# Cutting each projection chain in two, with other TensorE work placed between the halves

## The diff under test

`proj` is split into `proj_part` for matmuls 0 to 7 and 8 to 15 of a chain. In the retention stage the small operations of a step are handed to `proj` and are issued between the halves instead of ahead of the chain. In the attention stage `a0` keeps the first half, a new thunk `a0b` holds the second, and `dC` now stands between them; a tile has one more thunk for `merge` to place. No arithmetic is added or dropped.

```diff
@@ -423,15 +423,20 @@
 
         zi = [0]
 
-        def proj(t, g, c0, c1):
+        def proj_part(t, g, c0, c1, i, k0, k1):
+            wb = wbuf[g % 2]
+            for kc in range(k0, k1):
+                MM(zps[i][:, c0:c1], xgT[:, kc, t * 128:(t + 1) * 128], wb[:, kc, c0:c1], kc == 0, kc == 15,
+                   [("wbuf", g % 2, kc // 4), "R1", ("R1k", kc)], [("zps", i)], kc == 15)
+
+        def proj(t, g, c0, c1, mid=None):
             i = zi[0] % 2
             zi[0] += 1
-            ps = zps[i]
-            wb = wbuf[g % 2]
-            for kc in range(16):
-                MM(ps[:, c0:c1], xgT[:, kc, t * 128:(t + 1) * 128], wb[:, kc, c0:c1], kc == 0, kc == 15,
-                   [("wbuf", g % 2, kc // 4), "R1", ("R1k", kc)], [("zps", i)], kc == 15)
-            return ps, ("zps", i)
+            proj_part(t, g, c0, c1, i, 0, 8)
+            if mid is not None:
+                mid()
+            proj_part(t, g, c0, c1, i, 8, 16)
+            return zps[i], ("zps", i)
 
         def finalize(o_ap, o_key, sg_ap, sg_key, gain_ap, gain_key, fchunk, ot_idx):
             fc, fk = fcols(3)
@@ -476,7 +481,7 @@
                 G = 4 if own else 2
                 if j == 0:
                     stats(t)
-                ps, pk = proj(t, g, c0, 512)
+                ps, pk = proj(t, g, c0, 512, mid=lambda: small_ops(t))
                 if own and g3 is not None:
                     ps3, pk3 = proj(t, g3, 0, 512)
                 z = zs[t % 2]
@@ -562,7 +567,7 @@
                     ACT(mixedT[:, h, (t - 8) * 128:(t - 7) * 128], tps[:, hl * 128:(hl + 1) * 128], AF.Copy,
                         [("tps", 0), "cst"], [("mixT", h)], scale=C("retgn", h, h + 1))
 
-            for s_ in range(16 + 5):
+            def small_ops(s_):
                 if 8 <= s_ - 5 < 16:
                     rEe(s_ - 5)
                 if 8 <= s_ - 4 < 16:
@@ -571,8 +576,12 @@
                     rD1(s_ - 3)
                 if 0 <= s_ - 2 < 16:
                     rC(s_ - 2)
+
+            for s_ in range(16 + 5):
                 if s_ < 16:
                     rA(s_)
+                else:
+                    small_ops(s_)
 
         for j in (range(nj) if stage >= 1 else []):
             ret_pair(j)
@@ -599,7 +608,15 @@
                 def a0():
                     if t == 0:
                         ensure_loaded(g)
-                    st[t] = proj(t, g, c0, 512 if own else 384)
+                    i = zi[0] % 2
+                    zi[0] += 1
+                    st[("zi", t)] = i
+                    proj_part(t, g, c0, 512 if own else 384, i, 0, 8)
+
+                def a0b():
+                    i = st[("zi", t)]
+                    proj_part(t, g, c0, 512 if own else 384, i, 8, 16)
+                    st[t] = (zps[i], ("zps", i))
 
                 def a1():
                     ps, pk = st[t]
@@ -632,7 +649,7 @@
                     if own:
                         RECIP(sge[:, 0:128], sge[:, 0:128], ["sge"], ["sge"])
                         TT(dsg[bs][:, t - 8, :], zb_[:, 384:512], sge[:, 0:128], ALU.mult, [zk, "sge"], [("dsg", bs, t - 8)])
-                return [a0, a1, a2, a3, a4] if own else [a0, a1, a2, a3]
+                return [a0, a0b, a1, a2, a3, a4] if own else [a0, a0b, a1, a2, a3]
 
             def dC(t):
                 own = t >= 8
```

## The computation

```python
u = rmsnorm(h, attn_norm)
z = u @ w_in                                   # 2048 -> 7168 columns
rq, rk, rv, rg, dq, dk, dv, dg = split(z)
ro = retention(rope(rq), rope(rk) * RET_DK ** -0.5, rv)   # state carried over the sequence
ro = rmsnorm(ro, ret_gn) * silu(rg)
do = diff_attention(rmsnorm(dq), rmsnorm(dk), dv, lam)    # softmax pair, subtracted
do = rmsnorm(do, diff_subln) * (1 - lam_init) * silu(dg)
h = h + concat([ro, do]) @ w_out
gate = sigmoid(rmsnorm(h, ple_norm) @ w_ple_gate)
h = h + gate * (p @ w_ple_proj)
```

## Where the time went without the edit

| What | Value |
|---|---|
| Time before | 1919.05 us, median of 2 runs (1917.02 to 1921.08) |
| Profiled execution: time, span of the slowest core | 1919.43 us, 1917.9 us |
| TensorE matmuls (PE) | 1434.3 us busy, 75% of the span, 7419 instructions |
| ScalarE (ACT) | 669.2 us, 35% |
| VectorE (DVE) | 578.6 us, 30% |
| GpSimd (POOL) | 336.3 us, 18% |
| Chain matmuls of the two changed stages (`zps<-wbuf,xgT`) | 742.9 us busy, 3328 of them; TensorE idle before them 109.6 us |
| Attention matmuls (`pO<-Vaug,PT`) | 228.5 us busy, 1728 of them; idle before them 89.1 us |
| Transposes `tps<-identb,qkn` and `tps<-identb,mtok` | idle before them 91.4 and 108.9 us |

### One profiled run, no edit

One profiled execution on the slowest core, in us unless ns is written; L12 is line 12 of the kernel. 1 busy time (PEld: TensorE's weight loads), 2 busy tenths in 40 slices (PEclk: granted clock), 3 DMA queues, 4 the chain that ended last, 5 costly groups with the idle time before them and its releaser, 6 DMA issues.

```text
span 1917.9 us, 24541 instructions; the slowest of 8 cores (1894.6 to 1917.9 us)
## 1 busy us (share of the span) xinstructions
PE 1434.3 (75%) x7419; PEld 693.9 (36%) x7419; DVE 578.6 (30%) x1653; ACT 669.2 (35%) x1738; POOL 336.3 (18%) x511
## 2 busy tenths in 40 slices
PE   0277567883968677887887878878878787994898
PEld 0133233431434433533434334334343333442443
DVE  1124412253124233233332332333223311214233
ACT  1343323232233433444444344434444342014211
POOL 1122234322332111111111111111111100110100
PEclk9988779896879887888888878878778756996899
DMA  9952060302402300303003011030030002783471
GB/s 275 279 168 78 22 88 1 45 1 28 61 5 41 44 1 3 42 1 44 1 1 45 1 17 28 1 45 1 1 45 1 1 1 42 140 154 71 83 154 72
DMA packets 61249, 102.22 MB, mean 53 GB/s; under 512 B 3008, under 2 KB 48064, under 8 KB 56768
## 3 DMA queue, kind: packets, MB, share of 16 engines
q0 software_dynamic: 47008, 47.72, 17.8%
q1 hardware_dynamic: 14112, 52.93, 8.5%
HBM read 139.96 MB, written 8.39 MB: 77 GB/s over the span
## 4 chain that ended last, share of the span: by engine, by line
PE 49%; ACT 14%; DVE 12%; issue 10%; DMA 10%; POOL 5%; DVEq 1%; ACTq 0%; SPq 0%; POOLq 0%
PE zps L329 32%; PE pO L326 7%; DMA xr<-xc 4%; POOL sm L314 3%; PE pA L329 3%; ACT PT L293 3%; DVE sge L311 3%; PE pB L329 3%; DMA xT<-xcT 3%; PE tps L332 2%; DMA wbuf<-w_in 2%; ACT zsb L293 1%; DMA xs<-xc 1%; ACT mixedT L293 1%; ACT xs L293 1%
## 5 line engine op out<-in xcount | busy, mean ns | idle before, releaser
L329 PE MATMUL zps<-wbuf,xgT 128*128 128x512 bf16 (+2 forms) x3328 | 742.9, 387 | 109.6 <-DMA wbuf<-w_in 76.5
L329 PEld LDWEIGHTS zps<-wbuf,xgT 128*128 128x128 bf16 x3328 | 357.9, 111 | 435.7 <-issue 239.0
L314 POOL TENSOR_TENSOR sm<-sm,mhalf 128x2 f32<-128x2 f32 (+3 forms) x193 | 158.0, 819 | 1072.5 <-DVE sm L299 1037.7
L326 PE MATMUL pO<-Vaug,PT 128*128 128x129 bf16 (+2 forms) x1728 | 228.5, 250 | 89.1 <-ACT PT L293 82.9
L326 PEld LDWEIGHTS pO<-Vaug,PT 128*128 128x128 bf16 (+2 forms) x1728 | 127.9, 107 | 226.5 <-issue 210.7
L293 ACT ACTIVATE PT<-pB 128x512 bf16<-128x512 f32 (+1 forms) x224 | 120.7, 539 | 197.6 <-PE pB L329 194.7
L293 ACT ACTIVATE PT<-pA 128x512 bf16<-128x512 f32 x224 | 127.8, 570 | 131.0 <-PE pA L329 130.5
L308 DVE TENSOR_REDUCE sm<-zsq 128x4 f32<-128x256 f32 (+1 forms) x128 | 45.1, 352 | 267.7 <-ACT zsq L293 267.4
L329 PE MATMUL zps<-wbuf,mixedT 128*128 128x512 bf16 x512 | 116.1, 388 | 9.7 <-DVE h L302 9.1
L329 PE MATMUL zps<-wbuf,hnT 128*128 128x512 bf16 x512 | 117.4, 383 | 0.4 <-PE tps L454 0.4
L311 DVE RECIPROCAL sge<-sge 128x128 f32<-128x128 f32 (+1 forms) x80 | 114.5, 1432 | 7.2 <-DVE sge L297 0.5
(11 more groups left out here) (97 smaller groups left out, 1229.7 us busy)
## 6 DMA issues: line engine op xcount, KB each, us to landing
wbuf<-w_in POOLq DMA_DIRECT2D x56, 512.0 KB, 13.8
xT<-xcT SPq DMA_DIRECT2D x16, 1024.0 KB, 14.3
xs<-xc SPq DMA_DIRECT2D x16, 1024.0 KB, 6.0
wbuf<-w_out POOLq DMA_DIRECT2D x16, 512.0 KB, 15.3
xr<-xc SPq DMA_DIRECT2D x32, 256.0 KB, 6.4
wbuf<-w_gate POOLq DMA_DIRECT2D x16, 512.0 KB, 12.3
y<-ot SPq DMA_DIRECT2D x32, 256.0 KB, 2.3
cst<-cst SPq DMA_DIRECT2D x1, 1507.5 KB, 9.6
```

The source lines that it names most:

```text
L314: S.op("pool", lambda e: e.tensor_tensor(out=out, in0=in_, in1=mhalf[:, 0:n], op=ALU.pow), list(reads) + ["mhalf"], writes)
L326: S.op("pe", lambda e: e.matmul(out, lhsT, rhs, start=start, stop=stop, skip_group_check=True), reads, writes, inc=inc)
L329: S.op("pe", lambda e: e.matmul(out, lhsT, rhs, start=start, stop=stop), reads, writes, inc=inc)
```

## Expected

Retention was taken as bound by a loop through ScalarE and VectorE, while in attention TensorE waits for ScalarE's exponentials. The sum was 1919 - 5 - 21 - 7 + 3 = 1889 us, likeliest 1893 us, range 1862 to 1924 us.

## Measured

The edit saved 2.3% of the run time.

The changed kernel takes 1875.98 us (median of 9 runs, 1869.37 to 1881.63) against 1922.29 us (median of 8) for the kernel before in the same comparison. The ratio is 0.9768 with a 95% interval of 0.9744 to 0.9793: faster by 2.3%. Executions in which the cores of one die ran at a lower clock are left out of the ratios; in two of the experiments that leaves one and two executions, and these are judged by their traces.

What follows compares the result with a forecast made beforehand.

Steps and rivals of the forecast that it cites:

- the change leaves the order of those two queues as it was: Retention stage: ScalarE's and VectorE's queues keep their order, so the wait moves to the next chain's start; 0 to 10 us.
- the waits for rQT: Retention stage: TensorE loses 52.7 us in 20 waits for this copy; little comes back, as TensorE isn't the bound.
- the chain halves as fillers in the attention stage: Attention stage: one more 8-matmul filler between steps for each of 112 merged tiles hides exponential waits; 21 us come back.
- the waits for dQT: Attention stage: 26 waits of 3.3 us, most around a head's end where VectorE is full, shrink by perhaps 5 to 10 us.
- the slower side: Normalised qkn has less time to be ready; 0.3 us in each of 128 tiles adds 38 us, 1957 us; slower: chance 0.06.
- the head that runs alone: This head loses about 3 us, as its transposes come half a chain sooner.

## Afterwards

### Why the prediction was right in its sum and wrong in its parts

**The main cause.** The largest part of the gain, 21 of some 45 us, comes from `stats`, the row statistics that the first pair of heads (pair 0) computes for every tile. The edit moved them ahead of the step's small operations in the queues of ScalarE, VectorE and GpSimd. The kernel before with this move alone, and no chain cut, takes 1897.4 us against 1918.3 us; the changed kernel with the move undone takes 1897 to 1904 us, and its first pair ends at 219.2 us as before, instead of 192.9. A step of pair 0 is a loop through ScalarE, VectorE and GpSimd in which the rotary input zs follows the copy of the transposed query rQT. Before, a 1.91 us Square and the power behind it stood between the two, 3.20 us from start to start; now it is 0.16 us, and a late step takes 11.23 us instead of 13.76 us. The rest of the gain comes from the cut chains: some 10 us in the retention stage and 9 to 14 us in the attention stage.

**Right: the total and its direction; how it came about was partly luck.** 1893 us was named as likeliest with a range of 1862 to 1924 us; 1876 us was measured, -45 us where -26 us was forecast. "Faster by over 2%" had a chance of 0.27 and "within 2%" one of 0.67; it is faster by 2.3%. The two stages were weighed the wrong way round: 5 us were expected from retention and 25 us from attention, and 33 us and 9 us came. The two errors made up for each other in part, so the total says little for the reasoning.

**Wrong: "the change leaves the order of those two queues as it was".** That was said of ScalarE's and VectorE's queues, and it was the reason for allowing retention 0 to 10 us. It holds for pairs 1 to 3, which don't compute `stats`, and there the forecast stands: pair 2's step went from 10.76 us to 10.71 us, and pairs 1 to 3 together from 332.0 us to 325.2 us. It fails for pair 0, which ends 26.4 us earlier. The loop had been read from pair 2 only, and pair 0 was taken to be like it.

**Right: the waits for rQT aren't what bounds retention.** TensorE's waits for the copy of rQT went from 52.7 to 46.5 us, while those for a chain's PSUM bank zps rose from 8.9 to 18.9 us, as it was said that the wait would move to the start of the next chain. Over three steps of pair 0 TensorE is busy 30.46 us of 41 before the change, VectorE 19.38 us, ScalarE 17.17 us and GpSimd 9.90 us (the stretch, then busy time and number of instructions for TensorE, its weight loads, VectorE, ScalarE and GpSimd, granted clock, DMA share, GB/s):

```profile
178.00:219.00 41.00, 30.46 (x132) 13.41 (x132) 19.38 (x36) 17.17 (x45) 9.90 (x18) 0.83 0.15 52
```

No engine is full, and still the loop through the three less busy ones sets the step: moving work in their queues, with TensorE's queue unchanged, gave 21 us. The Trainium skill, in "Perfetto Trace Analysis" under "Identifying the Most-Contended Engine", says to optimise the engine with the highest occupancy first, and to judge TensorE's headroom not by its matmul time but by its share of the peak rate and its weight loads. Here the weight loads take 13.41 us and VectorE 19.38 us; but the move made no engine's work less, only its order another, so a ranking by occupancy doesn't point to this gain.

**What the cut adds to retention.** With `stats` ahead, the stage ends at 548.4 us with whole chains and at 538.5 us with cut ones. Half of that lies in pair 0, which ends at 197.6 and 192.9 us. With whole chains the transposes of qkr (the rotated query and key) wait there for the copy mixedT, which then stands behind the Square, and the chain comes late for ysb (2.48 us in one step). The other half lies in pairs 1 to 3; which wait it comes from there isn't shown. With `stats` behind, cut chains end at 563.8 us, where whole ones ended at 571.3 and 567.7 us in two kernels. So the cut is worth some 10 us after the move and 4 to 8 us without it.

**Over-sized: the chain halves as fillers in the attention stage.** 32 fewer waits for the exponentials and 21 us were expected. Measured as means of eight cores, the waits went from 129 to 109, but the rest grew longer, and the sum only went from 82.4 us to 79.3 us. A further 5 to 10 us were expected from the waits for dQT (the copy of the transposed query); they grew, from 85 to 98 us, and those for the copy of the transposed key, dKT, from 3 us to 22 us. With the transposes put back behind the second half, the dKT waits are 5.4 us again and the stage takes 1021.6 us instead of 1027.9: their earlier place costs 6 us. The rise that was feared for the slower side, waits for the normalised input qkn of the transposes, is 0.7 us.

**Right: the head that runs alone.** 3 us were to be lost; from the last rV copy to the last Vaug copy of head 0 it takes 84.0 us instead of 81.3 us, and 81.8 us with the transposes behind the second half (means of the eight cores).

**Not foreseen: the busy time.** The attention stage with cut chains is 9 to 14 us shorter although TensorE idles 18 us more in it, because its busy time falls by 28 to 33 us, at a granted clock of 0.82 instead of 0.80. The same holds in three kernels with whole chains there and three with cut ones, with the retention stage before or after the change. The clock accounts for all of it: TensorE was busy 338 us at the lower level of the clock and 479 us at the higher one before, 281 and 507 us after; with the lower level counted at half its time, as its clock is half the other, that is 647 to 648 us in all six kernels (means of the eight cores). The clock fell to the lower level some 55 times a core in this stage before and some 45 times after; but with the transposes behind the second half it was 52 times, with 300 us busy at the lower level, so the number of falls alone doesn't tell the gain. What in the finer mixing of chain halves and attention steps keeps the clock at its higher level for longer stays open.

### What to carry to other kernels

When an edit moves a block of calls past another, list what changed place in every engine's queue, for each variant of the loop: here a part that the prediction didn't name, a 1.9 us operation and what hangs on it in one pair of four, gave nearly half of the gain. Where no engine is full, follow one period of the step from an instruction back to itself, over the order of the queues as well as over the data. Work moved to a place where its engine only waits shortens the step by as much as really leaves the loop: 3.04 us went from between two copies on ScalarE, 0.5 us of it came back on GpSimd, and the step fell by 2.53 us. A wait that shrinks on an engine outside the loop can come back under another name: 6 us less for rQT, 10 us more for zps.

### What was not expected of the hardware

In the attention stage, cut chains left TensorE with more idle time and less busy time for the same matmuls (us, means of the eight cores): 214 and 817 us before, 233 and 788 us after, granted clock 0.80 and 0.82. A chain's matmul in that stage took 383 ns on average before and 369 ns after.

How much hangs on the clock is seen in single chains of the kernel before. In pair 0 TensorE waited 3.34 us in front of a transpose at 194.85 us; the 32 matmuls behind it ran at the lower of the clock's two levels (1.2 GHz) for most of the stretch from 195.50 to 198.70 us, and took 8.75 us in all. In pair 2, at 425.42 us and with a wait of 1.01 us ahead, 32 matmuls took 7.07 us at the higher level (2.4 GHz). A wait as long as the first isn't needed for the lower level: the chain ahead of that one took 8.44 us, with waits of 2.88 us and 1.09 us before it.

```profile
194.85 0.27 PE L332 MATMUL tps<-identb,qkr 128*128 128x128 bf16 x2 [3.34 <-ACT mixedT L293]
...
194.96 8.75 PE L329 MATMUL zps<-wbuf,xgT 128*128 128x512 bf16 x32
...
196.46 0.15 PEld L329 LDWEIGHTS zps<-wbuf,xgT 128*128 128x128 bf16 x1 [0.27 <-issue]
196.89 0.15 PEld L329 LDWEIGHTS zps<-wbuf,xgT 128*128 128x128 bf16 x1 [0.28 <-issue]
...
414.71 8.44 PE L329 MATMUL zps<-wbuf,xgT 128*128 128x512 bf16 x32
```

The stretches (the granted clock is the third figure from the end):

```profile
195.50:198.70 3.20, 3.20 (x10) 1.17 (x8) 3.10 (x2) 0.00 (x0) 0.00 (x0) 0.52 0.22 92
...
425.50:432.40 6.90, 6.90 (x34) 2.96 (x31) 5.41 (x10) 0.37 (x2) 1.05 (x2) 1.00 0.00 0
```

At the lower level the weight loads, one for each matmul, stood 0.43 us apart, and a matmul of the fast chain took 7.07 / 32 = 0.221 us on average. The Trainium skill, in "TensorE: Matmul & The Clock Gate" under "Wait — 56ns, not 53.3ns?", gives 426.7 ns and 215.7 ns between the starts of back-to-back matmuls of 512 columns at the two levels; the trace agrees within 6 ns.
